# Order of lanes, gate parts and value transposes in a gated delta-net stage, and weight slots converted in two halves

## What was changed

- The high part of a slot is made by two instructions, of half a slot (two blocks of 512 columns) each; GpSimd waits for the first before its first two subtractions and for the second before the other two.
- Lanes of two tiles form a wave: they start two turns apart (0, 2, 4, 6), and the second wave starts 24 turns after the first. The loop has 54 turns in place of 66. The four squares of a lane's output stand in one turn in place of four. The product of the solve with a tile's first chunk of values (`solved_values`) is issued one turn later.
- Outputs are normalised in batches of 16, 12 and 4 heads in place of 24, 4 and 4, at other turns.
- Gate parts: gate piece (5, 0) stands ahead of the loop, the other 20 parts go four to an entry over five entries; before, 24 parts went three to an entry over eight.
- Ahead of the loop: half of the value transposes stand around gate piece 4, while the norm is worked out, and VectorE takes them between the mean and Newton's step; keys are scaled before queries, and keys and values use other PSUM banks.

```diff
--- before.py
+++ after.py
@@ -45,8 +45,8 @@
 TURNS = BUILD_TURNS + LAST_STEP
 
 RECURRENCE_TURNS = (TURNS, TURNS + 1, TURNS + 2, TURNS + 3)
-SQUARE_TURNS = (TURNS + 4, TURNS + 5, TURNS + 6, TURNS + 7)
-TILE_TURNS = 12
+SQUARE_TURN = TURNS + 4
+WAVE_TURNS = TURNS + 4
 
 GLA_FILLERS = {0: (2, 0), 1: (2, 1), 2: (3, 0), 3: (3, 1), 5: (4, 0), 6: (4, 1)}
 
@@ -73,7 +73,7 @@
 SCORE_BANKS = ((0, 1), (2, 3), (4, 7))
 
 
-OUT_BATCHES = (slice(24), slice(24, 28), slice(28, 32))
+OUT_BATCHES = (slice(16), slice(16, 28), slice(28, 32))
 OTHER = (slice(CHUNK, P), slice(CHUNK))
 OUT_BANKS = (4, 6, 2, 3, 5, 7, 4, 6)
 
@@ -95,18 +95,25 @@
 FOX_FILLERS = fox_fillers()
 
 
+def first_turn(tt, g):
+
+    return WAVE_TURNS * (tt // 2) + 4 * (tt % 2) + 2 * g
+
+
 def staggered():
 
-    for n in range((TT - 1) * TILE_TURNS + TILE_TURNS // 2 + SQUARE_TURNS[0]):
+    for n in range(first_turn(TT - 1, 1) + SQUARE_TURN):
         for tt in range(TT):
             for g in range(2):
-                turn = n - tt * TILE_TURNS - g * (TILE_TURNS // 2)
-                if 0 <= turn <= SQUARE_TURNS[-1]:
+                turn = n - first_turn(tt, g)
+                if 0 <= turn <= SQUARE_TURN:
                     yield tt, g, turn
 
 
-GATE_PARTS = [(c, odd, k) for c in (5, 6, 7) for odd in range(2) for k in range(HALF)]
-PARTS_A_TIME = 3
+GATE_PARTS = [(c, odd, k) for c in (5, 6, 7) for odd in range(2) for k in range(HALF)][HALF:]
+PARTS_A_TIME = 4
+KEYS_FIRST = (4, 5, 6, 7, 0, 1, 2, 3)
+SPREAD_BANKS = (6, 7, 0, 1)
 
 
 def lane(tt, g):
@@ -651,8 +658,9 @@
             pool.memset(chunk_tri[0:CHUNK, CHUNK:], 0.0).then_inc(consts, 1)
 
             def split(pair, odd):
-                pool.wait_ge(w_high, 2 * pair + odd + 1)
                 for k in range(HALF):
+                    if k % 2 == 0:
+                        pool.wait_ge(w_high, 4 * pair + 2 * odd + k // 2 + 1)
                     pool.tensor_tensor(w_lo[:, odd, k], raw[:, odd, k], w_hi[:, odd, k].bitcast(F32), ALU.subtract)\
                         .then_inc(w_split, 1)
 
@@ -1317,15 +1325,6 @@
                     all_free(st)
                     pe.wait_ge(gdn["silu"], 16)
                     norm_sums(st, list(range(8)), 8, bank[1])
-                    for odd in range(2):
-                        gate_piece(4, odd)
-                    pe.wait_ge(rows_r, st["norms"] + 1)
-                    for n in range(8):
-                        if n >= 4:
-                            pe.wait_ge(gdn["qk_ready"], n - 3)
-                        pe.matmul(bank[4 + n % 4][:], selector[0:8, n], scratch(st)["reciprocals"][0:8], start=True, stop=True)\
-                            .then_inc(gdn["spread"], 1)
-                    pe.wait_ge(gdn["qk_ready"], 8)
 
                     def turn_values(n):
                         tt, g = divmod(n, 2)
@@ -1336,16 +1335,35 @@
                                                buf_b[:, 4 * g + i, tt * P:tt * P + P], ident[:])
                         ins.then_inc(gdn["values_full"], 1)
 
-                    for n in range(4):
+                    def spread_norms(j):
+                        if j >= 4:
+                            pe.wait_ge(gdn["qk_ready"], j - 3)
+                        pe.matmul(bank[SPREAD_BANKS[j % 4]][:], selector[0:8, KEYS_FIRST[j]], scratch(st)["reciprocals"][0:8],
+                                  start=True, stop=True).then_inc(gdn["spread"], 1)
+
+                    for n in range(2):
                         turn_values(n)
+                    gate_piece(4, 0)
+                    for n in range(2, 4):
+                        turn_values(n)
+                    gate_piece(4, 1)
+                    pe.wait_ge(rows_r, st["norms"] + 1)
+                    for j in range(4):
+                        spread_norms(j)
+                    for n in range(4, 8):
+                        turn_values(n)
+                    for j in range(4, 8):
+                        spread_norms(j)
                     for tt in range(TT):
-                        if tt >= 2:
+                        if tt < 2:
+                            pe.wait_ge(gdn["values_rows"], 7 + tt)
+                        else:
                             pe.wait_ge(gdn["keys_rows"], tt - 1)
                         for h in range(GDN_QK):
-                            ins = pe.transpose(bank[6 + tt % 2][:, h * P:h * P + P],
+                            ins = pe.transpose(bank[4 + tt % 2][:, h * P:h * P + P],
                                                buf_a[:, GDN_QK + h, tt * P:tt * P + P], ident[:])
                         ins.then_inc(gdn["keys_full"], 1)
-                        turn_values(4 + tt)
+                    gate_piece(5, 0)
                     pe.wait_ge(gdn["factors"], 1)
 
                     crossings = [0]
@@ -1504,7 +1522,7 @@
                             products(tt, g)
                         if BUILD_TURNS <= turn < TURNS:
                             solve_step(tt, g, turn - BUILD_TURNS + 1)
-                        if turn in (RECURRENCE_TURNS[0] - 1, RECURRENCE_TURNS[2]):
+                        if turn in RECURRENCE_TURNS[0::2]:
                             solved_values(2 * tt + (turn == RECURRENCE_TURNS[2]), g)
                         if turn in RECURRENCE_TURNS:
                             part = RECURRENCE_TURNS.index(turn)
@@ -1552,7 +1570,8 @@
                     return
                 used = [] if isinstance(pair, int) and pair == 0 else [(w_used[odd], pair)]
                 wait_all(act, (w_loaded[odd], 32 * (pair + 1)), *used)
-                act.activation(w_hi[:, odd], raw[:, odd], ACT.Copy).then_inc(w_high, 1)
+                for m in range(2):
+                    act.activation(w_hi[:, odd, 2 * m:2 * m + 2], raw[:, odd, 2 * m:2 * m + 2], ACT.Copy).then_inc(w_high, 1)
 
             def high(st, h):
                 if st["kind"] == "project":
@@ -2039,7 +2058,7 @@
                         take_gate(n)
                     for tt in range(TT):
                         act.wait_ge(gdn["keys_full"], tt + 1)
-                        act.activation(key_rows[:, tt], bank[6 + tt % 2][:], ACT.Copy).then_inc(gdn["keys_rows"], 1)
+                        act.activation(key_rows[:, tt], bank[4 + tt % 2][:], ACT.Copy).then_inc(gdn["keys_rows"], 1)
 
                     def decays(tt, g):
 
@@ -2111,8 +2130,9 @@
                             new_values(2 * tt + RECURRENCE_TURNS.index(turn) // 2, g)
                         if turn in RECURRENCE_TURNS[1::2]:
                             take_out(2 * tt + RECURRENCE_TURNS.index(turn) // 2, g)
-                        if turn in SQUARE_TURNS:
-                            square_out(tt, g, SQUARE_TURNS.index(turn))
+                        if turn == SQUARE_TURN:
+                            for i in range(4):
+                                square_out(tt, g, i)
                         if entry in at_entry:
                             c = finished[at_entry.index(entry)]
                             wait_bank(act, st, c // 4, c % 4)
@@ -2122,7 +2142,7 @@
                             act.activation(buf_d[:, 5:8], buf_d[:, 5:8], ACT.Silu).then_inc(gdn["z_taken"], 1)
                         if (tt, g) == (2, 1) and turn in (TURNS, TURNS + 2):
                             weights_high(st["pair"] + 2, (turn - TURNS) // 2)
-                        if (tt, g, turn) == (TT - 1, 1, BUILD_TURNS + 13):
+                        if (tt, g, turn) == (TT - 1, 1, BUILD_TURNS + 2):
                             out_root(0)
                         if (tt, g, turn) == (TT - 1, 1, RECURRENCE_TURNS[2]):
                             out_root(1)
@@ -2160,11 +2180,13 @@
                 link(dve.reciprocal(y, root_of))
                 return newton(u, y, t)
 
-            def norm_rows(st, src, n_rows, count, eps, norm=0, base=0, n_squares=16):
+            def norm_rows(st, src, n_rows, count, eps, norm=0, base=0, n_squares=16, meanwhile=None):
 
                 dve.wait_ge(squares_used, st["squares"] + base + n_squares)
                 u, y, t = [scratch(st, norm)[n][0:n_rows] for n in ("mean_squares", "reciprocals", "newton")]
                 dve.tensor_scalar(u, src[0:n_rows], 1.0 / count, eps, ALU.mult, ALU.add).then_inc(root_in, 1)
+                if meanwhile:
+                    meanwhile()
                 dve.wait_ge(root_out, st["roots"] + norm + 1)
                 newton(u, y, t).then_inc(rows_r, 1)
 
@@ -2769,17 +2791,31 @@
                     dve.wait_ge(w_used[1], st["pair"])
                     link(dve.memset(delta_state[:], 0.0))
                     make_selector(gdn["selector"], GDN_V)
-                    norm_rows(st, bank[1], 8, 1, RMS_EPS, n_squares=8)
-                    for n in range(8):
-                        dve.wait_ge(gdn["spread"], n + 1)
-                        dve.scalar_tensor_tensor(buf_a[:, n], buf_a[:, n], float(P) ** -.5 if n < GDN_QK else 1.0,
```

(34 more changed lines are left out.)

## What the kernel has to compute

```python
q, k = l2_norm(q), l2_norm(k)              # 4 key and query heads, 8 value heads of 128
# chunks of 64 rows: solve a unit lower triangular system for u and w, then
def step(state, inp):
    uu, ww, qkk, qd, kd, dec = inp
    v_new = uu - jnp.einsum('bhld,bhdv->bhlv', ww, state)
    o = jnp.einsum('bhld,bhdv->bhlv', qd, state) + jnp.einsum('bhlm,bhmv->bhlv', qkk, v_new)
    state = state * dec[..., None, None] + jnp.einsum('bhld,bhlv->bhdv', kd, v_new)
    return state, o
...
o = rms_norm(o, o_gain).reshape(bsz, s, GDN_WIDTH).astype(xn.dtype)
return (o * jax.nn.silu(z)) @ w_out
```

## Baseline

| | us |
|---|---|
| time, median of 3 (lowest, highest) | 2511.02 (2502.83, 2512.67) |
| profiled execution: its own time | 2505.89 |
| profiled execution: span | 2504.2 |
| TensorE matmuls busy | 2375.5 (95%) |
| VectorE busy | 990.5 (40%) |
| ScalarE busy | 892.8 (36%) |
| GpSimd busy | 945.8 (38%) |
| mean granted TensorE clock | 0.981 |

### Profiler output for the unedited kernel

One profiled execution on the slowest core, in us unless ns is written; L12 is line 12 of the kernel. 1 busy time (PEld: TensorE's weight loads), 2 busy tenths in 40 slices (PEclk: granted clock), 3 DMA queues, 4 the chain that ended last, 5 costly groups with the idle time before them and its releaser, 6 DMA issues.

```text
span 2504.2 us, 33177 instructions
## 1 busy us (share of the span) xinstructions
PE 2375.5 (95%) x13336; PEld 1919.2 (77%) x13336; DVE 990.5 (40%) x1767; ACT 892.8 (36%) x1374; POOL 945.8 (38%) x710
## 2 busy tenths in 40 slices
PE   7999999999999979999999988999999999999997
PEld 6877777768758967877786657888888888888885
DVE  5534245245635534643314784522102354412203
ACT  4334434233434543334423443422223323322311
POOL 3423343134410013441443222554454554554544
PEclk9999999999989979999999999999999999999999
DMA  5332222032300013333222121323232233233231
GB/s 144 71 64 68 78 85 84 34 79 70 101 34 3 3 35 76 68 82 53 78 86 83 34 68 51 97 88 101 84 128 90 86 101 101 87 98 101 84 121 65
DMA packets 136738, 191.82 MB, mean 77 GB/s; under 512 B 30992, under 2 KB 84624, under 8 KB 136608
## 3 DMA queue, kind: packets, MB, share of 16 engines
q1 hardware_dynamic: 127296, 183.61, 25.0%
q10 hardware_dynamic: 9312, 6.35, 0.9%
HBM read 187.84 MB, written 2.10 MB: 76 GB/s over the span
## 4 chain that ended last, share of the span: by engine, by line
issue 62%; POOL 32%; PE 4%; DVE 1%; DMA 0%; POOLq 0%; ACT 0%; SPq 0%; DVEq 0%; ACTq 0%
POOL weights_low L656 32%; PE bank L687 1%; PE bank L688 1%; PE bank L689 1%; DMA weights_raw<-in_fox_w_in_dram 0%; POOLq L661 0%; DVE x L2312 0%; DVE x L2336 0%; DVE x L2310 0%; DVE row_statistics L2286 0%; DVE row_statistics L2344 0%; POOLq L654 0%; ACT weights_high L1555 0%; SPq L536 0%; SPq L547 0%
## 5 line engine op out<-in xcount | busy, mean ns | idle before, releaser
L656 POOL TENSOR_TENSOR weights_low<-weights_raw,weights_high 128x512 fp32r<-128x512 f32 x688 | 932.7, 1387 | 1535.8 <-ACT weights_high L1555 1535.8
L687 PE MATMUL bank<-xt_high,weights_high 128*128 128x512 f32 (+1 forms) x1600 | 610.5, 382 | 16.8 <-POOL weights_low L656 12.6
L689 PE MATMUL bank<-xt_high,weights_low 128*128 128x512 f32 (+1 forms) x1600 | 598.7, 374 | 0.0
L688 PE MATMUL bank<-xt_low,weights_high 128*128 128x512 f32 (+1 forms) x1600 | 598.1, 374 | 0.0
L1555 ACT ACTIVATE weights_high<-weights_raw 128x2048 fp32r<-128x2048 f32 x172 | 329.1, 1914 | 687.3 <-PE bank L689 675.3
L687 PEld LDWEIGHTS bank<-xt_high,weights_high 128*128 128x128 f32 x1600 | 303.5, 190 | 86.1 <-POOL weights_low L656 24.6
L689 PEld LDWEIGHTS bank<-xt_high,weights_low 128*128 128x128 f32 x1600 | 302.9, 189 | 54.5
L688 PEld LDWEIGHTS bank<-xt_low,weights_high 128*128 128x128 f32 x1600 | 303.3, 190 | 49.4
L687 PE MATMUL bank<-weights_high,xt_high 128*128 128x512 f32 x512 | 207.1, 404 | 8.0 <-DVE xt_low L2323 4.4
L689 PE MATMUL bank<-weights_high,xt_low 128*128 128x512 f32 x512 | 201.1, 393 | 0.0
L688 PE MATMUL bank<-weights_low,xt_high 128*128 128x512 f32 x512 | 200.3, 391 | 0.0
(11 more groups left out here) (393 smaller groups left out, 2995.9 us busy)
## 6 DMA issues: line engine op xcount, KB each, us to landing
weights_raw<-in_fox_w_in_dram SPq DMA_DIRECT2D x64, 512.0 KB, 5.9
weights_raw<-in_ffn_w_gate_dram SPq DMA_DIRECT2D x44, 512.0 KB, 4.0
weights_raw<-in_ffn_w_up_dram SPq DMA_DIRECT2D x44, 512.0 KB, 4.9
weights_raw<-in_ffn_w_down_dram SPq DMA_DIRECT2D x40, 512.0 KB, 4.4
weights_raw<-in_gla_w_in_dram SPq DMA_DIRECT2D x24, 512.0 KB, 4.2
weights_raw<-in_gdn_w_in_dram SPq DMA_DIRECT2D x24, 512.0 KB, 4.5
weights_raw<-in_attn_w_qkv_dram SPq DMA_DIRECT2D x24, 512.0 KB, 4.4
weights_raw<-in_conv_w_in_dram SPq DMA_DIRECT2D x24, 512.0 KB, 4.6
```

Source lines behind the costliest of these rows:

```text
L656: pool.tensor_tensor(w_lo[:, odd, k], raw[:, odd, k], w_hi[:, odd, k].bitcast(F32), ALU.subtract)\
L687: pe.matmul(out_ap, lh, rh, start=first, stop=False)
L688: pe.matmul(out_ap, lh, rl, start=False, stop=False)
L689: return pe.matmul(out_ap, ll, rh, start=False, stop=last)
```

## Expected

TensorE was taken to bound the GDN stage, where the change acts. Savings of 11 us in the loop, 6 ahead of it and 3 in waits for splits sum to 20: 2511 - 20 = 2491 us, range 2476 to 2504.

## On the chip

The kernel needs nearly the same time, 0.31% less.

The changed kernel takes 2499.37 us (median of 20 runs), the kernel before 2506.65 us: a ratio of 0.9969, with a 95% interval of 0.9954 to 0.9984. It is 7 us faster, where 20 were forecast (the forecast counted from the median of the first three runs, 2511.02 us). One of the 20 runs took 2729.81 us at a mean granted clock of 0.827 and is left out of the ratio; the 19 others lie between 2492.02 and 2510.26 us.

The account below looks back on a forecast made before the run.

Parts of the forecast that it names:

- The conversion in two halves brings 3 us: Splits of weight slots: the first split begins about 0.9 us earlier, cutting TensorE's 19.6 us of waits; counted as 3 us.
- The feared delay of ScalarE: Attention: the doubled conversions, 172 more instructions, hold up ScalarE; part of the slower case ending near 2526 us.
- Ahead of the loop 6 us are saved: Before the GDN loop: four of eight value-transpose groups move into the norm's time, a gate piece covers the last wait.
- The middle of the loop costs the same, the ends save 11 us: GDN loop: 54 turns for 66 save nothing where TensorE is full, but 11 us where few lanes are alive.
- The gaps near the start: Start of the GDN loop, while lanes fill and one lane's step leaves TensorE idle: 3 us taken back.
- At the tail 10 us were to be won: End of the GDN loop: 7 us back from 902.7 to 922.9 us, 3 from smaller gaps from 880 on.
- a way to the slower side: Uneven waves wait on ScalarE, doubled conversions delay attention: near 2526 us; chance 0.04 for slower by over 0.5%.

## Afterwards

### Why the prediction was partly wrong

The range, 2476 to 2504 us, held the time; the predicted 2491 us and the gain of 20 us were too good. The measured gain was 7 us, or 0.3%; a gain of over 0.5% had been given a chance of 0.74, one within 0.5% 0.22. That the time lies only 8 us from the forecast is in part luck: the forecast counted from 2511 us, while the kernel before has a median of 2506.65 over 20 runs.

**The main cause.** The gain is that of the conversion in halves, and the GDN part adds nothing to it that the runs show. With only the conversion in two halves put into the kernel before, it took 2495.08 us against 2509.59 (ratio 0.9939, 0.9923 to 0.9955); with the whole change but this conversion it took 2511.47 (1.0010, 0.9995 to 1.0025). The changed GDN loop took 196.6 us instead of 187.6 where a gain of 11 had been forecast, and that ate what was won elsewhere.

**"The conversion in two halves brings 3 us."** A weight slot's high part is made in two instructions, so that GpSimd's first subtraction starts earlier. The mechanism was right (the first split starts earlier, TensorE waits less), the size was not. TensorE's waits for the splits fell from 19.6 us in 41 pieces to 11.3 in 24 with the halves alone, 8.3 us, and the span by 8.0; the runs' medians differ by more, 14.5 us. The feared delay of ScalarE by 172 more instructions did not show: it was busy 16 us more with the halves alone and the kernel was faster.

**"Ahead of the loop 6 us are saved."** The stretch from the squares to the first build went from 35.6 to 33.6 us, and it now holds a gate piece of 12 matmuls, 2.8 us at 0.23 us each, that stood in the loop before. 2.0 and 2.8 are 4.8 us of the 6. That step held about, though the stretch varies: 32.0 to 37.2 us over the six profiled executions that have it in the changed form.

**"The middle of the loop costs the same, the ends save 11 us."** This is the step that failed: the middle cost more in two ways, the start lost where it was to win, and only the tail did in kind what was forecast.

- The middle was taken to keep the full clock. It did not: half-clock time in the loop rose from 25 to 55 us, and between 800 and 880 us from none to 31. When the lanes run in two waves, the builds of the second (operands with 8 rows) fall together with the recurrence of the first (64 rows), and the clock fell at 810 us with TensorE shown busy and without a wait, eight matmuls going from 1.16 to 2.07 us. In a second profiled execution it fell at the next such place, at 823 us, again without a wait. With those matmuls made to read all 128 rows, their number and columns unchanged (the added rows hold zeros or another chunk's values, so the result is not the reference's), half-clock time in the loop was 17 us and the loop 188.8 us, beside 43 and 194.0 for the changed kernel in the same series. With the lanes started as before and all else changed, it was 29 us and the loop 191.4.
- The middle was also taken to stay filled. It did not: TensorE idled 7.6 us from 800 to 880 us where it had idled 1.7. From 837 to 866 us, where the second wave begins, it waits for ScalarE five times, 6.0 us in all, the longest 1.93 us. Windows from 800 to 880 us and from there to the transposes of the output, first of the kernel before, then of the changed kernel:

```profile
800.00:880.00 80.00, 78.32 (x1582) 71.89 (x1580) 42.16 (x106) 45.17 (x125) 2.78 (x3) 1.00 0.01 3
880.00:922.90 42.90, 33.64 (x402) 29.00 (x400) 13.60 (x31) 20.90 (x48) 7.55 (x6) 0.75 0.15 50
```

```profile
800.00:880.00 80.00, 72.38 (x1265) 65.86 (x1266) 40.09 (x99) 39.25 (x104) 0.00 (x0) 0.81 0.01 2
880.00:922.90 42.90, 37.60 (x458) 32.72 (x452) 13.33 (x35) 25.85 (x65) 9.89 (x8) 0.88 0.14 50
```

- The gaps near the start were to shrink by 3 us. They grew, from 4.0 us to 5.5 up to 800 us. The gate parts, which had kept TensorE busy to 759 us, are spent by 743; the waits for ScalarE's decays of a new lane rose from 1.3 to 6.6 us, 4.1 of them here, the longest 3.09, and the clock fell to half within it. That is read from the traces; the gate parts were not put back alone.
- At the tail 10 us were to be won. In kind this held: from 880 us on TensorE idled 5.3 us for 9.3, and 10.5 us were at half clock for 21.6. But part of the serial piece only moved. Before, ScalarE's table loads for the output's norm held TensorE 2.95 us ahead of the last keys step; now they stand at 862 us, amid the solve of the second wave. In the changed kernel's timelines of ScalarE and TensorE:

```profile
861.92 1.28 ACT L2119 ACT_TABLE_LOAD   x1
863.21 0.22 ACT L2119 ACTIVATE gdn_out_norms<-gdn_out_norms 128x16 f32<-128x16 f32 x1
863.44 1.28 ACT L2120 ACT_TABLE_LOAD   x1
```

```profile
865.28 0.68 PE L1400 MATMUL bank<-inverse_transposed,cross_blocks 64*64 64x64 f32 x16 [1.93 <-ACT solve L2088]
```

The last lane's final chunk still runs alone at half clock, and the transposes of the output then wait 3.56 us where they waited 2.38. The sum of the loop: TensorE busy 178.2 us for 172.7 (slower matmuls, although 12 of the gate's matmuls had left the loop), idle 18.4 for 14.9; what the tail gave back, the middle and the start took.

**How much of it is the clock.** Not all. The loop missed the forecast by 20 us (9.0 longer for 11 shorter). With the matmuls of few rows made to read all 128, so that only 17 us were at half clock, the loop took 188.8 us: 5 to 8 us came back (from 194.0 and 196.6), and 12 did not: idle time was to shrink, and even then TensorE idled 21.2 us for 14.9 before. The waves as such did not raise that sum. With the lanes started as before, and the rest of the change kept, TensorE idled 20.7 us, so fewer turns saved 1 to 2 us of idle time (18.4 and 19.7), and the slower matmuls took more (178.2 and 174.3 us busy for 170.7). The rise from 14.9 us thus came with the rest of the GDN part; which piece of it (gate parts, batches of outputs, the later product) was not separated. The prediction had named a way to the slower side, lanes of a wave waiting together on ScalarE (2526 us); the waits are there at the start of the second wave, but far smaller. How large the waves' own cost is in the kernel's time was not resolved: without them it took 2495.01 us (0.9915 to 0.9959 of before), with them 2499.37 and 2494.5 in two series.

**The scatter.** The 19 runs of the changed kernel follow the clock. Seven between 2492.0 and 2493.5 us have a mean granted clock of 0.976 to 0.979, the six between 2507.3 and 2510.3 have 0.970 to 0.972. A line fitted through the 19, with the half-clock time worked out from the mean clock, gives 0.42 us of time for one at half clock, with a correlation of 0.95. The kernel before scatters too (2501.74 us at 0.981, 2515.22 at 0.975). A single profiled execution is a poor base for terms of a few microseconds.

The Trainium skill, "TensorE: Matmul & The Clock Gate", Part 1, says that the engine's clock is gated between half and full rate by how busy it has recently been. The fall within the idle time of 3.09 us agrees with it. The fall at 810 us came with matmuls shown busy for 9.87 of the 10 us before, so busy time as this profile models it was not enough to tell.

### What to carry to other kernels

When a schedule is packed tighter, look at what will stand next to what on TensorE: the same thin matmuls (few rows) that ran at the full clock while solve steps stood between them went with a halved clock when they were brought together. A loop that is bound by one engine in the middle has little to win from fewer turns: what its tail gave back here, the seam between the two waves took. Work that fills its start, such as independent gate parts, is probably better spread until enough lanes are alive; the traces suggest this, and no run tested it. And cheap changes that let a starved engine start earlier, here a conversion in two halves, can be worth more than a reordered loop: run the parts of a combined change one by one.

### What the runs showed of the hardware that was not expected

- The granted clock of TensorE depends on more than the time it is shown busy. Making the builds read 128 rows for 8, and the recurrence's writes 128 for 64, left their durations at full clock the same (1.15 and 1.16 us for eight) and lowered half-clock time in the loop from 43 to 17 us in the same series, with mean clocks of 0.981 to 0.984 over four runs for 0.971 to 0.980 over five. Whether it is the rows or the values in them was not separated.
- A pair of dense fp32r matmuls of 512 columns between float32 ones held TensorE for 0.58 to 0.66 us, where two in a run of such matmuls take 0.46.
- An activation of 128x2048 takes 1.91 us and two of 128x1024 take 1.05 us each: 0.19 us more for the pair, for a first half that is ready 0.86 us earlier.
